# Rotary half of the attention scores on 64 contraction rows, in pairs, with the PSUM banks divided four, two and two

## The edit

The padding of the rotary query goes: `qrot` gets each head's 64 rotary values twice (one copy for each half of the rows) in place of once beside zeros. The rotary matmul of a step then contracts 64 rows, in even places of a batch on rows 0 to 63 and in odd places on rows 64 to 127. The rotary products of four steps (of two in pass 0) are issued together, in an event `rp` ahead of the first of the four; they open their banks, and the latent products (`sc`) close them, one by one, as before. Four steps need four score banks, so the ring for the other products has two. The last of the four in `rp` waits for the exponential of the score step just before it. The order of all events is new: the tables, the list for the start, and the rule that puts other work between steps, which now puts most of it behind every fourth step. Two latent tiles (5 and 6) go through a copy on ScalarE, and the copies of two transposed input tiles (1 and 2) go from VectorE to ScalarE. The dummy matmuls (`HOT`) are 54 before and after, in other places.

```diff
--- before.py
+++ after.py
@@ -16,7 +16,8 @@
 WIN = (2, 4, 8, 16)
 NP = 8
 NT = 16
-NB = 3
+NB = 2
+NS = 4
 
 
 def rows_of(t):
@@ -32,37 +33,49 @@
 
 ON_PE = ("gb", "xtr", "lat", "ctr", "wa", "qa", "qr", "qt", "v", "ga", "wf", "pim", "pi", "pg", "ot", "op", "lot", "lop")
 XT_DMA = 7
-XT_DVE = (0, 1, 2, 4)
-RAW_PS = 7
+XT_DVE = (0, 4)
+RAW_PS = 5
 QT_DMA = 3
 AHEAD = 2
+KNOB = {
+    "last": 1.3, "other": 5.72}
 
 
 LATENT = {
-    "xtr0": 0, "sq0": 0, "xs0": 0.05, "lat0": 0.09, "xtr1": 0.131, "lat1": 0.14, "cn0": 0.21, "ctr0": 0.35, "sq1":
-    0.36, "cn1": 0.37, "xs1": 0.44, "ctr1": 0.48, "v0": 0.57, "v1": 0.64, "v2": 0.76, "qa0": 0.8, "qa1": 0.88,
-    "qr0": 0.58, "qr1": 0.72, "qt": 0.9}
+    "xtr0": 0.7183, "sq0": 0, "xs0": 0.1361, "lat0": 0, "xtr1": 0.6696, "lat1": 0, "cn0": 0, "ctr0": 0.2076,
+    "sq1": 0.1094, "cn1": 0.0785, "xs1": 0.4653, "ctr1": 0.3292, "v0": 0.3987, "v1": 0.4986, "v2": 0.9026,
+    "qa0": 0.7999, "qa1": 0.995, "qr0": 0.6409, "qr1": 0.7023, "qt": 0.9675}
 POOLING = {
-    "pi0": 0.06, "pi1": 0.08, "win0": 0.08, "win1": 0.21, "mean0": 0.32, "win2": 0.4, "pm0": 0.42, "win3": 0.64,
-    "mean1": 0.73, "pm1": 0.84}
+    "pi0": 0.0689, "pi1": 0.1006, "win0": 0.2073, "win1": 0.2351, "mean0": 0.2892, "win2": 0.5286, "pm0":
+    0.7635, "win3": 0.7099, "mean1": 0.7774, "pm1": 0.7795}
 PROJECT = {
-    "ot": 0, "op00": 0.22, "op01": 0.44, "ssq0": 0.54, "op10": 0.56, "op11": 0.64, "fin0": 0.92, "ssq1": 0.98,
-    "fin1": 0.99, "yl0": 0.9199, "yl1": 0.9899}
+    "ot": 0.1039, "op00": 0.1373, "op01": 0.2819, "ssq0": 0.2957, "op10": 0.4849, "op11": 0.5889, "fin0":
+    0.7041, "ssq1": 0.995, "fin1": 0.995, "yl0": 0.6012, "yl1": 0.7715}
 
 EARLY = """
-    sq0 sq1 gb2 xs0 gb0 load1 rot1 xs1 gb1 rot0 sq2 xtr0 lat0 xtr1 xs2 load0 load2 cn0 sq3 lat1 xtr2 ctr0 xs3
...
-    op000 op001 op010 v31 xs10 sc112 ssq0 mean10 win13 pm10 pv110 op011 qt3 ssq1 yl2 fin0 ot1 yl3 fin1 mean11 sc113 pm11
-    pv111 qa31"""
+    xs0 gb2 load1 gb1 sq0 xs1 sq1 gb0 xtr0 load0 xtr1 rot0 sq2 lat0 xs2 lat1 cn0 xtr2 sq3 xs3 lat2 sq4 cn1 rot1
...
+    win13 qt3 op000 ao10 ot1 op001 ssq0 op010 op011 mean10 pv110 mean11 qa31 pm10 xs10 pv111 fin0 pm11 ssq1 yl3
+    sc113 fin1"""
 
 HOT = {
...
+
+
+def batches():
+
+    out = []
+    for p in range(NP):
+        steps, n = attention_steps(p), (4 if p else 2)
+        out += [tuple(steps[i:i + n]) for i in range(0, len(steps), n)]
+    return out
 
 
 def event_of(name):
@@ -160,7 +173,7 @@
                 at += 1
             ev.append(("sc", st))
             done = (i + 1) / len(steps) * total
-            while at < len(fill) and share[fill[at]] * total < done - 0.5 * total / len(steps):
+            while at < len(fill) and share[fill[at]] * total < done - KNOB["last" if i % 4 == 3 else "other"] * total / len(steps):
                 ev.append(fill[at])
                 at += 1
 
@@ -176,6 +189,8 @@
 
     ev += [("lop", 0, 0)] + late + [("lop", 0, 1), ("lop", 1, 0), ("lot", 1), ("lop", 1, 1)]
     ev += [("add", i, hf) for i in range(2) for hf in range(2)] + [("last", 0), ("last", 1)]
+    for some in batches():
+        ev.insert(ev.index(("sc", some[0])), ("rp", some))
 
     for k in ("sq", "xs", "xtr", "lat", "cn", "ctr", "qr", "qt", "win", "mean", "pm", "ssq", "fin", "yl", "op", "sc", "pv", "ao"):
         mine = [e for e in ev if e[0] == k]
@@ -243,12 +258,14 @@
             b = len(ring) % (NB if ("scores",) in ring else 8)
 
             if e == ("lop", 1, 1):
-                b = NB + len(step_no) % 3
+                b = NB + (len(step_no) + 1) % NS
+            elif e == ("lop", 1, 0):
+                b = NB + len(step_no) % NS
             elif e == ("lot", 1):
-                b = NB + (len(step_no) + 1) % 3
+                b = NB + (len(step_no) + 2) % NS
             fills[b] += 1
             ring[e] = (b, fills[b])
-        elif e[0] == "sc" and ("scores",) not in ring:
+        elif e[0] == "rp" and ("scores",) not in ring:
             ring["scores",] = tuple(fills)
     early = ring["scores",]
 
@@ -270,7 +287,7 @@
             return es.enter_context(nc.semaphore(name))
 
         banks = [es.enter_context(nc.psum_tensor("bank%d" % i, [128, 512], F32)) for i in range(8)]
-        sbank, obank, gbank = banks[0:3], banks[3:5], banks[5:8] + banks[0:5]
+        sbank, obank, gbank = banks[0:NS], banks[NS:NS + 2], banks[NS + 2:8] + banks[0:NS + 2]
 
         def unit_bf(b):
             return gbank[b][:].bitcast(BF16).rearrange("p (c m) -> p c m", c=8)
@@ -370,7 +387,7 @@
         s_po = sem("s_po")
         s_sc, s_ex, s_pv, s_rd, s_ao = sem("s_sc"), sem("s_ex"), sem("s_pv"), sem("s_rd"), sem("s_ao")
         s_oss, s_oms, s_ors, s_fin = sem("s_oss"), sem("s_oms"), sem("s_ors"), sem("s_fin")
-        s_qz, s_half, s_gain, s_la, s_lv, d_last = sem("s_qz"), sem("s_half"), sem("s_gain"), sem("s_la"), sem("s_lv"), sem("d_last")
+        s_half, s_gain, s_la, s_lv, d_last = sem("s_half"), sem("s_gain"), sem("s_la"), sem("s_lv"), sem("d_last")
 
         def xn_of(t):
 
@@ -410,7 +427,15 @@
             return tb[:, g - 1, 16:272] if g % 2 else ta[:, g, 16:272]
 
         def s_bank(st):
-            return sbank[step_no[st] % 3]
+            return sbank[step_no[st] % NS]
+
+        def score_parts(p, m):
+
+            if m <= 2 * p:
+                return [(slice(0, 512), key_block(m), lambda q: q)]
+            return [(slice(0, 256), key_block(m), lambda q: q[:, :, 128:256]),
+                    (slice(256, 512), edge(p),
+                     lambda q: q.rearrange("q h (s t) -> q h s t", s=2)[:, :, :, 64:128])]
 
         def p_of(st):
             return pTb[step_no[st] % 4]
@@ -596,7 +621,7 @@
                 elif kind == "lot":
                     hp = ev[1]
                     if hp:
-                        e.wait_ge(s_ex, len(step_no) - 1)
+                        e.wait_ge(s_ex, len(step_no) - NS + 3)
                     e.wait_ge(s_ao, 8 * (NP - 1) + 4 * hp + 4)
                     for k in range(4):
                         ins = e.transpose(out=unit_bf(b)[:, k, :],
@@ -608,8 +633,8 @@
                     if first(("pool", NP - 1)):
                         e.wait_ge(s_po, 4 * NP)
                         after(("lot", 0))
-                    if (i, hf) == (1, 1):
-                        e.wait_ge(s_ex, len(step_no) - 2)
+                    if i:
+                        e.wait_ge(s_ex, len(step_no) - NS + 1 + hf)
                     for c in range(6):
                         src = (poT[(NP - 1) % 2][:, c] if c < 4 else aoT[(NP - 1) % 2][:, c - 4])[:, 128 * i:128 * i + 128]
                         e.matmul(bank[:, 0:512], lhsT=src, rhs=wo[:, c, 512 * hf:512 * hf + 512], start=(c == 0),
@@ -624,33 +649,33 @@
                                        rhs=wo[:, c, 512 * hf:512 * hf + 512], start=False, stop=(c == 7),
                                        skip_group_check=True)
                     ins.then_inc(filled[b], 1)
+                elif kind == "rp":
+                    for k, st in enumerate(ev[1]):
+                        p, hp, m = st
+                        i = step_no[st]
+                        if first(("qt", p)):
+                            if on_pe(("qt", p)):
+                                after(("qt", p))
+                            else:
+                                qt_landed(e, p)
+                        if first("pads"):
+                            e.wait_ge(s_kz, 2)
+                        if i >= NS:
+                            e.wait_ge(s_ex, i - NS + 1)
+                        elif early[NB + i]:
+                            e.wait_ge(emptied[NB + i], early[NB + i])
+                        r = slice(64 * (k % 2), 64 * (k % 2) + 64)
+                        for part, (cols, which, of) in enumerate(score_parts(p, m)):
+                            q = qr[p % 3][r, hp].rearrange("q (h t) -> q h t", h=2)
+                            e.matmul(s_bank(st)[:, cols], lhsT=keys[r, 1, which], rhs=of(q), start=(part == 0),
+                                     stop=False, skip_group_check=True)
                 elif kind == "sc":
                     p, hp, m = st = ev[1]
-                    i = step_no[st]
                     if first(("q", p, hp)):
                         after(("qa", p, hp))
-                        if on_pe(("qt", p)):
-                            after(("qt", p))
-                        else:
-                            qt_landed(e, p)
-                    if first("pads"):
-                        e.wait_ge(s_kz, 2)
-                    if i >= 3:
-                        e.wait_ge(s_ex, i - 2)
-                    elif early[NB + i]:
-                        e.wait_ge(emptied[NB + i], early[NB + i])
-
-                    if m <= 2 * p:
-                        parts = [(slice(0, 512), key_block(m), lambda q: q)]
-                    else:
-                        parts = [(slice(0, 256), key_block(m), lambda q: q[:, :, 128:256]),
-                                 (slice(256, 512), edge(p),
```

(52 more changed lines are left out.)

## The program it belongs to

```python
D_MODEL, BATCH, SEQ, CHUNK, N_META, Q_BLOCK = 1024, 8, 2048, 64, 16, 128
N_HEADS, QK_NOPE, QK_ROPE, V_HEAD, Q_LORA, KV_LORA = 4, 128, 64, 128, 256, 128

def _attend(qn, qr, q_ids, kn, kr, vv, k_ids):
    """qn (B,Q,H,dn) qr (B,Q,H,dr) kn (B,K,H,dn) kr (B,K,dr) vv (B,K,H,dv)."""
    scale = (QK_NOPE + QK_ROPE) ** -0.5
    s = (jnp.einsum("bqhd,bkhd->bhqk", qn, kn) + jnp.einsum("bqhd,bkd->bhqk", qr, kr)) * scale
    mask = k_ids[None, :] <= q_ids[:, None]          # chunks of 64 tokens
    s = jnp.where(mask[None, None], s, jnp.finfo(jnp.float32).min)
    p = jax.nn.softmax(s, axis=-1).astype(vv.dtype)
    return jnp.einsum("bhqk,bkhd->bqhd", p, vv)

def hybrid_layer(h, cos, sin, chunk_id, ...):        # one layer
    u = rmsnorm(h, norm_g) @ w_in
    pool_in, pool_gate, c_q, c_kv, k_r, attn_gate = jnp.split(u, SPLIT_POINTS, axis=-1)
    pool_out = silu(pool_gate) * pool_mixer(pool_in, pool_w, pool_scale)   # windows 2, 4, 8, 16
    q = (rmsnorm(c_q, q_norm_g) @ w_q_b).reshape(B, L, N_HEADS, QK_NOPE + QK_ROPE)
    q_nope, q_rope = q[..., :QK_NOPE], apply_rope(q[..., QK_NOPE:], cos, sin)
    kv = (rmsnorm(c_kv, kv_norm_g) @ w_kv_b).reshape(B, L, N_HEADS, QK_NOPE + V_HEAD)
    k_nope, v, k_rope = kv[..., :QK_NOPE], kv[..., QK_NOPE:], apply_rope(k_r, cos, sin)
    attn_out = silu(attn_gate) * mla_attention(q_nope, q_rope, k_nope, k_rope, v, chunk_id)
    return h + jnp.concatenate([pool_out, attn_out], axis=-1) @ w_out
# 16 meta tokens are put ahead of the 2048; a final rmsnorm follows and drops them again
```

## Where the time went without the edit

| | before |
|---|---|
| time, median of 3 runs | 332.48 us (331.61 to 332.49) |
| profiled execution: time | 332.62 us |
| profiled execution: span of the slowest core | 331.1 us (cores 324.6 to 331.1) |
| granted TensorE clock, by core | 0.992 to 0.995 |
| TensorE matmul busy | 306.6 us, 93% |
| ScalarE busy | 208.3 us, 63% |
| VectorE busy | 200.5 us, 61% |
| GpSimd busy | 60.6 us, 18% |
| the chain that ended last | TensorE 71%, DMA 17%, the rest 12% |

### Its profile

How to read it: one execution, slowest core, us unless ns; L and a number is a source line. 1 busy time by engine, 2 the same in 40 slices (tenths; PEclk the granted TensorE clock), 3 DMA queues, 4 the chain that set the end, 5 groups by cost and what they waited for, 6 DMA issues and landing times.

```text
span 331.1 us, 7952 instructions; the slowest of 8 cores (324.6 to 331.1 us)
## 1 busy us (share of the span) xinstructions
PE 306.6 (93%) x2321; PEld 195.8 (59%) x2361; DVE 200.5 (61%) x450; ACT 208.3 (63%) x440; POOL 60.6 (18%) x128
## 2 busy tenths in 40 slices
PE   6789797988899999999999999999999999999990
PEld 2246355856746655765676656755667656755650
DVE  0359615786868798558855787165832565055735
ACT  3347475696925876586758766676757647665624
POOL 4284451013203120022002200020000000000002
PEclk9999999999999999999999999999999999999996
DMA  7979999596919884890286017600175004400113
GB/s 136 202 188 151 241 138 173 114 211 205 174 34 195 212 184 117 163 238 16 37 187 171 3 33 161 158 2 3 32 206 146 2 1 116 110 0 3 64 65 127
DMA packets 34667, 39.07 MB, mean 118 GB/s; under 512 B 24993, under 2 KB 26673, under 8 KB 34626
## 3 DMA queue, kind: packets, MB, share of 16 engines
q1 hardware_dynamic: 32034, 31.09, 38.0%
q0 software_dynamic: 2448, 6.95, 14.4%
q10 hardware_dynamic: 144, 0.52, 0.5%
HBM read 31.34 MB, written 8.39 MB: 120 GB/s over the span
## 4 chain that ended last, share of the span: by engine, by line
PE 71%; DMA 17%; issue 3%; POOL 3%; DVE 2%; ACT 1%; SPq 1%; DVEq 0%; POOLq 0%; ACTq 0%
PE bank L652 17%; PE bank L568 14%; PE bank L593 14%; PE bank L674 8%; PE bank L540 7%; DMA wag<-w_ag 5%; DMA wpiT<-w_piT 4%; PE bank L475 4%; DMA xt<-x 4%; DMA wo<-w_o 3%; PE bank L615 2%; DMA xnT<-xs 1%; PE bank L504 1%; PE bank L682 1%; PE bank L513 1%
## 5 line engine op out<-in xcount | busy, mean ns | idle before, releaser
L801 ACT ACTIVATE pTb<-bank 128x512 bf16<-128x512 f32 x128 | 74.6, 596 | 24.5 <-PE bank L652 20.9
L652 PE MATMUL bank<-qr,keys 128*128 128x512 bf16 (+1 forms) x159 | 54.2, 357 | 1.3 <-issue 0.2
L674 PEld LDWEIGHTS bank<-Vaug,pTb 128*128 128x128 bf16 x512 | 38.5, 98 | 23.0 <-issue 0.9
L674 PE MATMUL bank<-Vaug,pTb 128*128 128x129 bf16 x512 | 48.4, 220 | 0.1
L1092 POOL TENSOR_SCALAR stat<-stat 128x1 f32<-128x1 f32 (+1 forms) x31 | 9.8, 315 | 206.5 <-DVE junk L1070 136.2
L652 PE MATMUL bank<-qa,keys 128*128 128x512 bf16 (+1 forms) x137 | 45.8, 353 | 0.1
L1032 DVE TENSOR_TENSOR y<-bank,y 128x512 f32<-128x512 f32 x28 | 19.2, 687 | 24.2 <-PE bank L593 24.2
L540 PE MATMUL bank<-wag,xnT 128*128 128x512 bf16 x125 | 29.6, 379 | 1.8 <-DMA wag<-w_ag 1.7
L568 PE MATMUL bank<-xnT,wpg 128*128 128x256 bf16 x256 | 29.4, 273 | 1.2 <-DMA wpg<-w_pg 1.2
L568 PE MATMUL bank<-xnT,wpi 128*128 128x256 bf16 x256 | 30.1, 273 | 0.0
L475 PE MATMUL bank<-wlat,xnT 128*128 128x448 bf16 x128 | 26.6, 352 | 3.2 <-DMA xnT<-xs 2.8
(11 more groups left out here) (133 smaller groups left out, 494.6 us busy)
## 6 DMA issues: line engine op xcount, KB each, us to landing
xt<-x SPq DMA_DIRECT2D x15, 512.0 KB, 6.5
y<-x SPq DMA_DIRECT2D x14, 512.0 KB, 4.5
out<-y SPq DMA_DIRECT2D x14, 512.0 KB, 5.3
wo<-w_o POOLq DMA_DIRECT2D x4, 512.0 KB, 10.4
rot<-rot_t SPq DMA_DIRECT2D x8, 128.0 KB, 5.8
wag<-w_ag POOLq DMA_DIRECT2D x2, 512.0 KB, 13.3
wpg<-w_pg POOLq DMA_DIRECT2D x2, 512.0 KB, 12.1
wpiT<-w_piT POOLq DMA_DIRECT2D x2, 512.0 KB, 13.1
```

The source lines that it names most:

```text
L652: ins = e.matmul(s_bank(st)[:, cols], lhsT=keys[:, half, which], rhs=of(q), start=(half == 0 and k == 0), stop=(half == 1), skip_group_che ...
L674: ins = e.matmul(o_ap(p, hp, h, i, 0, 129), lhsT=pt[:, 256 * h + 128 * i:256 * h + 128 * i + 128], rhs=Vaug[:, m, 2 * hp + h, 0:129], star ...
L801: e.activation(out=pt[:, :], in_=s[:, 0:512], func=AF.Exp, scale=SCALE).then_inc(s_ex, 1)
```

## Measured

Run time went up by 2.4%.

| | before | after |
|---|---|---|
| time, median | 332.33 us (331.61 to 332.49) | 340.22 us (340.02 to 340.71) |
| ratio | 1 | 1.0235, 95% interval 1.0206 to 1.0265 |
| profiled execution: span of the slowest core | 331.1 us | 338.5 us |
| start of the first score matmul, median of the cores | 61.9 us | 65.9 us |
| from the first to the last score matmul, median of the cores | 249.3 us | 252.3 us |

The kernel is 7.9 us slower. The three lower lines are worked out from the starts of the score matmuls in both traces. TensorE has the same columns to stream in each of these three parts in both kernels, so they can be compared: 4.0 us are lost ahead of the first score, 3.0 us in the score stages, where the change was to give, and 0.4 us at the end. On the slowest core of each kernel it is 3.6, 3.4 and 0.4 us, together the 7.4 us between the spans.

The account below looks back on a forecast made before the run. The prediction took TensorE to bound the kernel behind the first quarter. Its terms summed as 332.5 - 15.5 + 3 + 3 + 2 = 325 us, put at 324.5 us as the new order may hide part of the waits; range 317 to 332.

Parts of the forecast that it names:

- TensorE bounds the score stages: Behind the first quarter, TensorE busy all 33.00 us of the stages at 165 and 231 us; ScalarE 22 to 23.
- The halves run side by side and save 15.5 us: Rotary products: 144 x 0.215 = 31 us of TensorE time; paired on different row halves and banks, half goes, 15.5 us.
- Entering and leaving the 64-row form costs 0.08 us a batch, 3 us: At 37 batches: some 0.08 us each, about one exposed weight load less its overlap, 3 us in all.
- The last product of a batch waits 0.2 us for the exponential in the last passes, 3 us: In the last two passes: 0.2 us for each of 15 batches, behind a 0.60 us exponential, 3 us.
- The ring of two costs 1 us in the score stages: Over most passes: short products are soon waited for, behind a 0.6 us copy on ScalarE, 1 us.
- The ring of two costs about 1 us at the start: At the start: the same wait for short products with a ring of two, about 1 us.
- The strongest way to the other side: Halves don't run side by side; ring and exponential add 5 to 8 us, about 339 us; slower by over 0.3%: 0.17.

## Review

### Why the prediction was wrong

The forecast was 324.5 us (317 to 332), and 340.22 us came out, 1.0235 times the time of before. The main cause: a batch of 64-row products gives TensorE only half of what its streaming saves, because it stands still at both ends of the batch, and the new waits, inside the batches and around them, cost more (10.9 us) than the other half (7.6 us). On a core with complete records the rotary products take 28.9 us of the score stages in place of 30.7 (15.4 streaming, 7.7 in gaps at the ends of 37 batches, 5.8 waiting inside them, mostly for exponentials), while all other gaps grow from 9.8 to 14.9 us. That is +3.3 us where -15.3 us of streaming had gone. The start adds 3.6 us on the slowest core (4.0 us by the median of the cores), the end 0.4 us.

- **TensorE bounds the score stages: right.** Before, it streamed for 239 of their 249 us. After, its streaming and its gaps together still make up their length, and the gaps are what decided.
- **The halves run side by side and save 15.5 us: right.** Matmuls on the two halves start mostly 3 to 4 ns apart, and streaming falls by 15.3 us where both partners have their banks. The Trainium skill's page "TensorE: Matmul & The Clock Gate", section "The mechanism", tells of matmuls on different row groups starting about 4 ns apart; the trace agrees.
- **Entering and leaving the 64-row form costs 0.08 us a batch, 3 us: the first step that failed.** It costs 0.10 us going in and 0.11 us coming out, 7.7 us over 37 batches. The estimate took both ends together for less than one exposed weight load of 0.10 us. But each end by itself costs about as much as a load, and the records don't show an exposed load there: the load starts only some 0.09 us after the product before it has streamed, and the next product 4 ns behind the load, while between products on full rows the load lies under the product before it. The Trainium skill's page "TensorEngine Tiling (Array Packing)", section "Key Properties", says that changing the tiling mode drains TensorE; the trace agrees, with 0.10 and 0.11 us beside it. A batch of two gains 0.21 us of streaming and pays 0.21 us: with nothing but pairs of 64-row products put into the kernel before, the rotary products took 30.3 us in place of 30.7, and the kernel 340.92 us.
- **The last product of a batch waits 0.2 us for the exponential in the last passes, 3 us: too small.** The waits inside batches are 5.8 us, nearly double: 4.1 us in the 15 batches of the last two passes, and 1.8 us in earlier ones that the estimate left out. Thirteen of 37 batches are held up by 0.1 to 0.8 us beyond the gap at their end. It isn't only the last product: each product of a batch waits for its own bank, exponentials of 0.60 us come out more slowly than the products that need their banks, and a product whose partner is late streams alone (3.0 of the 5.8 us). With three quarters of each full exponential left out (0.28 us in place of 0.60), these waits fell to 1.9 us, the other gaps by 2.7 us, and the kernel to 333.22 us. The page "TensorEngine Tiling (Array Packing)" of the Trainium skill, section "PSUM Bottleneck", says that tiling speeds up TensorE but not the emptying of PSUM. These runs agree: in the same kernel and order the waits inside batches are 2.1 us with the products on full rows and 5.8 us with the halves.
- **The ring of two costs 1 us in the score stages: too small.** With only the banks divided anew (four for scores, two for the ring), in the old order, the score stages grew by 11.2 us. The new order is better at it, but the gaps outside the batches are still up by 5.1 us. The short exponential took 2.7 us of them away; how the 5.1 us divide between score banks, ring and order was not measured. With full rows in the new kernel the stages took 255.2 us against 249.3 us before: banks, batches and order cost 5.9 us, and the halves win 2.9 us of it back. The estimate looked at ScalarE's 0.60 us copy; with the ring of two in the old order, the waits come where the emptying engine is busy with something long, such as the 1.22 us of VectorE ahead of a 0.69 us addition, and a short product comes next.
- **The ring of two costs about 1 us at the start: too small as the price of the start.** The start costs 3.6 us on the slowest core, and not by the ring alone. The new list issues the gate weights at 28 us in place of 21 us, while the DMA engines are half idle between 20 and 30 us; TensorE then idles up to 3.5 us, and five of eight cores spend a stretch at 1.2 GHz behind it. No term of the sum looked at the first quarter beyond the ring. Loading these weights earlier only moved the wait (5.1 us, half clock on all cores, 341.85 us), and with the whole start of before put back the first score came 3.3 us earlier but the score stages took 3.4 us more (341.40 us). So which part of the start's order is at fault stays open.
- **The strongest way to the other side** had about the right time, 339 us, by luck: it let the halves not run side by side, so that nothing leaves TensorE. They do run side by side, and most of what they save is lost again at the ends of batches and in waits.

The sum with the measured terms: 332.3 - 15.3 + 7.7 + 5.8 + 5.1 + 0.4 + 3.6 = 339.6 us, against 340.22 us (streaming, ends, waits inside batches, other gaps, end, start; those of the score stages from one core with complete records, the end and the start from the slowest). The forecast had -15.5 + 3 + 3 + 2: every cost was set too low, and together by 14.6 us.

The waits were priced one by one. What the sum left out is that a microsecond taken from TensorE makes it ask for the next bank sooner, while the engine that empties the bank is no faster. The halves save 7.6 us net of their ends, and in the same kernel and order only 2.9 us of it came out of the score stages. That ScalarE is busy for only 20 to 23 of 33 us doesn't help: what counts is when the one bank that is asked for comes free.

### What to carry to other kernels

Products on half the rows can pay only in batches of more than one pair: count a gap at each end of every batch (0.10 and 0.11 us here, against 0.215 us saved per pair of 512 columns). Then look, for each bank that a batch opens, at when the engine that empties it is done. One bank over was not enough here: with pairs and three score banks the waits inside pairs were 5.9 us, as with batches of four and four banks (5.8 us). Whether more banks than that would remove them was not tried. Before giving a buffer of a ring away, look in the timeline for short products behind long ones, and for the longest single instruction of the engine that empties the ring: in the wait shown here that, and not the mean copy, set the length. When the order of the start is changed, compare the issue times of the weights and the granted clock of each core, not only the busy shares.

### What was not expected of the hardware

- A weight load for the other form doesn't start until some 0.09 us after the products before it have streamed (the load at 303.09 us, 0.42 us idle ahead of it), in all 37 batches. So a change between 128 and 64 rows costs 0.10 us in and 0.11 us out, the same in every batch that nothing else holds up.
- One idle stretch of TensorE of 3.5 us near 40 us was followed by a stretch at half clock on the slowest core, and one of 5.1 us near 27 us likewise on that kernel's slowest core. The chip's cores don't all meet it: in the first case five of eight, with waits of 2.0 to 3.5 us there, while the three others waited 0.4 to 1.5 us and ended 1.7 to 6.3 us earlier. The length of the one wait doesn't decide it alone: in the kernel before, a core idled 3.2 us near 73 us and stayed at full clock.
